# A bidirectional encoder layer: output projection, cross-attention and FFN norm as one tile pipeline

### Which function is being tuned?

```python
h = _rms_norm(x, g_mix_pre)
proj = h @ w_in                                   # 1024 -> 3344
attn_o = _window_attention(aq, ak, av, attn_sink) # 8 heads of 64, 2 kv heads, +-128 tokens
dn_o = _gated_deltanet(dqkv, dgate, dalpha, dbeta, ...)  # 4 heads of 128, both directions
mix = concatenate([attn_o, dn_o], -1) @ w_out     # 1024 -> 1024
x = x + _rms_norm(mix, g_mix_post)
# cross-attention, 4 heads of 256, into the 256 memory tokens
q = _rms_norm(x, g_cross_pre) @ w_cq
k, v = split(_rms_norm(mem, g_mem) @ w_ckv)
p = softmax(q @ k.T * 256 ** -0.5)
x = x + _rms_norm((p @ v) @ w_co, g_cross_post)
# SwiGLU, 1024 -> 2 x 2816 -> 1024
gu = _rms_norm(x, g_ffn_pre) @ w_gate_up
x = x + _rms_norm((silu(gu[..., :2816]) * gu[..., 2816:]) @ w_down, g_ffn_post)
```

### Which lines change?

- The phases from the output projection to the norm ahead of the FFN become one phase of 33 beats. In beat g, tile g has its output projection, tile g-2 is transposed into the queries' input, unit g-6 has its queries made, unit g-9 its scores and softmax, unit g-10 its transposes and values, tile g-14 the cross output projection, and tile g-16 is transposed for the FFN. Every stage has PSUM banks of its own: two for each projection, two for scores and values, one for queries and one for all transposes.
- One buffer mixT of 8 x 2048 holds in turn the mixer's output, the normed input of cross-attention, its output, and the input of the FFN.
- The softmax takes off its maximum. Scores have tokens on the partitions, the exponentials are normalised and then transposed. Roots are made by Ln and Exp.
- The memory's norm, keys and values become a phase ahead of the banded attention.
- In DeltaNet the buffers kgb and gib go from 4 to 2 and are filled six beats later, and of, og and oq go from 2 to 1. w_out and w_cq are loaded from the last unit's third beat.
- w_down is loaded in four pieces during the first half of the FFN's gate and up matmuls.

The diff, cut to its core:

```diff
...
+        kcT = A.alloc("kcT", [128, 8, 256], BF16, top=True)
+        vc = A.alloc("vc", [128, 2, D], BF16, top=True)
+        xm = [A.alloc("xm%d" % i, [128, D], F32) for i in range(2)]
+        memT = A.alloc("memT", [128, 8, 256], BF16)
+        wsm = [A.alloc("wsm%d" % i, [128, 8, 512], BF16) for i in range(2)]
+        norm_c_mem = alloc_norm("c")
+        free_norm("c")
+        A.release("xm0", "xm1", "memT", "wsm0", "wsm1", "cosT", "sinT", "ropeA0", "ropeA1", "ropeB0", "ropeB1")
+        mixT = A.alloc("mixT", [128, 8, S_LEN], BF16, top=True)
...
-        prb = [A.alloc("prb%d" % i, [128, S_LEN], BF16) for i in range(2)]
-        sqb = [A.alloc("sqb%d" % i, [128, S_LEN], BF16) for i in range(2)]
+        prb = [mixT[:, 4 + i, :] for i in range(2)]
+        sqb = [mixT[:, 6 + i, :] for i in range(2)]
...
-        dn_oT = A.alloc("dn_oT", [128, 4, S_LEN], BF16, top=True)
...
-        kgb = [A.alloc("kgb%d" % i, [128, 4, 128], BF16) for i in range(4)]
-        gib = [A.alloc("gib%d" % i, [128, 4, 128], BF16) for i in range(4)]
+        kgb = [A.alloc("kgb%d" % i, [128, 4, 128], BF16) for i in range(2)]
+        gib = [A.alloc("gib%d" % i, [128, 4, 128], BF16) for i in range(2)]
...
-        of = [A.alloc("of%d" % i, [128, 512], F32) for i in range(2)]
-        og = [A.alloc("og%d" % i, [128, 512], F32) for i in range(2)]
-        oq = [A.alloc("oq%d" % i, [128, 512], F32) for i in range(2)]
+        of = A.alloc("of0", [128, 512], F32)
+        og = A.alloc("og0", [128, 512], F32)
+        oq = A.alloc("oq0", [128, 512], F32)
...
+        wcq = A.view("kqT", [128, 8, D], BF16, at=16384)
...
+        gcpre, gcpost, gfpre = (A.alloc("g%d" % i, [128, D], F32, top=True) for i in range(3))
+        etmp2 = A.alloc("etmp2", [128, D], F32, top=True)
+        hb1 = [A.alloc("hb1%d" % i, [128, D], BF16) for i in range(2)]
+        hb2 = [A.alloc("hb2%d" % i, [128, D], BF16) for i in range(2)]
+        mjunk = A.alloc("mjunk", [128, D], BF16)
+        qcb = [A.alloc("qcb%d" % i, [128, 2, 512], BF16) for i in range(4)]
+        Pb = [A.alloc("Pb%d" % i, [128, 4, 256], BF16) for i in range(2)]
+        PTb = [A.alloc("PTb%d" % i, [128, 2, 512], BF16) for i in range(2)]
...
+        h3T = mixT
...
+        MB = 33
+        def on(g, off):
+            return 0 <= g - off < 16
+        TSEQ = []
+        for g in range(MB):
+            TSEQ += [(k_, g - o_) for k_, o_ in (("tp", 10), ("t2", 2), ("t3", 16)) if on(g, o_)]
+        TNO = {x: i for i, x in enumerate(TSEQ)}
...
+            begin(pe, "mem")
+            pe_norm(pe, "c", 2, norm_c_mem)
+            k = 0
+            for q4 in range(2):
+                pe.wait_ge(d_wm0 if q4 == 0 else d_wm1, 16)
+                if q4 == 0:
+                    pe.wait_ge(n_eva, 9)
+                    pe.wait_ge(n_evd, 9)
+                for nn in range(4):
+                    for c in range(8):
+                        ins = pe.matmul(out=bank(k % 8)[:, 0:256], lhsT=wsm[q4][:, c, nn * 128:(nn + 1) * 128], rhs=memT[:, c, :], start=c == 0, stop=c == 7)
+                    ins.then_inc(kv_mm, 1)
+                    k += 1
+            for q4 in range(2):
+                pe.wait_ge(d_wm0 if q4 == 0 else d_wm1, 32)
+                for mt in range(2):
+                    pe.wait_ge(kv_a, k - 7)
+                    for c in range(8):
+                        ins = pe.matmul(out=bank(k % 8), lhsT=memT[:, c, TS[mt]], rhs=wsm[q4][:, c, :], start=c == 0, stop=c == 7)
+                    ins.then_inc(kv_mm, 1)
+                    k += 1
+            pe.wait_ge(kv_mm, 12)
...
-            begin(pe, "oproj")
-            pe.wait_ge(d_wo, 48)
-            for t in range(NT):
-                pe_pair(pe, t, t, lambda c: attn_oT[:, c, TS[t]] if c < 4 else dn_oT[:, c - 4, TS[t]], wo, 8)
-            pe.wait_ge(ep_mm, 16)
...
+            begin(pe, "mid")
+            pe_mid(pe)
...
+        def pe_mid(pe):
+            def tbank(kind, i):
+                n = TNO[(kind, i)]
+                if n:
+                    pe.wait_ge(m_te, n)
+            for g in range(MB):
+                if on(g, 14):
+                    c_ = g - 14
+                    if c_ == 0:
+                        pe.wait_ge(d_wco, 32)
+                    pe.wait_ge(m_oc, 4 * (c_ // 4) + 4)
+                    if c_:
+                        pe.wait_ge(m_s2, c_)
+                    for c in range(8):
+                        for hf in range(2):
+                            ins = pe.matmul(out=bank(2 + hf), lhsT=mixT[:, c, TS[c_]], rhs=wco[:, c, CS[hf]], start=c == 0, stop=c == 7)
+                    ins.then_inc(m_c, 1)
+                if on(g, 10):
+                    u = g - 10
+                    pe.wait_ge(m_pn, u + 1)
+                    tbank("tp", u)
+                    for mt in range(2):
+                        for i in range(4):
+                            ins = pe.transpose(out=bankb(7)[:, 4 * mt + i, :], in_=Pb[u % 2][:, i, TS[mt]], identity=identb)
+                    ins.then_inc(m_tp, 1)
+                if on(g, 9):
+                    u = g - 9
+                    pe.wait_ge(m_qa, u + 1)
+                    pe.wait_ge(m_qv, u + 1)
+                    if u >= 2:
+                        pe.wait_ge(m_oc, u - 1)
+                    for i in range(4):
+                        for dc in range(2):
+                            ins = pe.matmul(out=pbig[2][:, 256 * i:256 * i + 256], lhsT=qcb[u % 4][:, dc, TS[i]], rhs=kcT[:, 2 * (u % 4) + dc, :], start=dc == 0, stop=dc == 1)
+                    ins.then_inc(m_s, 1)
+                if on(g, 6):
+                    u = g - 6
+                    if u == 0:
+                        pe.wait_ge(d_wcq, 16)
+                    pe.wait_ge(m_te, TNO[("t2", 4 * (u // 4) + 3)] + 1)
+                    if u:
+                        pe.wait_ge(m_qv, u)
+                    mid_q(pe, u, 0)
+                if on(g, 0):
+                    if g == 0:
+                        pe.wait_ge(d_wo, 48)
+                    else:
+                        pe.wait_ge(m_s1, g)
+                    for c in range(8):
+                        for hf in range(2):
+                            ins = pe.matmul(out=bank(hf), lhsT=mixT[:, c, TS[g]], rhs=wo[:, c, CS[hf]], start=c == 0, stop=c == 7)
+                    ins.then_inc(m_o, 1)
+                if on(g, 2):
+                    t = g - 2
+                    pe.wait_ge(m_h1, t + 1)
+                    tbank("t2", t)
+                    for c in range(8):
+                        ins = pe.transpose(out=bankb(7)[:, c, :], in_=hb1[t % 2][:, TS[c]], identity=identb)
+                    ins.then_inc(m_t2, 1)
+                if on(g, 10):
+                    u = g - 10
+                    pe.wait_ge(m_te, TNO[("tp", u)] + 1)
+                    pe.wait_ge(m_p, min(16, u + 2))
+                    for dc in range(2):
+                        for mt in range(2):
+                            ins = pe.matmul(out=bank(4 + dc), lhsT=vc[:, mt, TS[2 * (u % 4) + dc]], rhs=PTb[u % 2][:, mt, :], start=mt == 0, stop=mt == 1)
+                    ins.then_inc(m_v, 1)
+                if on(g, 6):
+                    u = g - 6
+                    pe.wait_ge(m_qa, u + 1)
+                    mid_q(pe, u, 1)
+                if on(g, 16):
+                    t = g - 16
+                    pe.wait_ge(m_h2, t + 1)
+                    tbank("t3", t)
+                    for c in range(8):
+                        ins = pe.transpose(out=bankb(7)[:, c, :], in_=hb2[t % 2][:, TS[c]], identity=identb)
+                    ins.then_inc(m_t3, 1)
+            pe.wait_ge(m_t3, 16)
+            pe.sem_inc(ph["pe"], 1)
+        def mid_q(pe, u, dc):
+            for c in range(8):
+                ins = pe.matmul(out=bank(6), lhsT=wcq[:, c, TS[2 * (u % 4) + dc]], rhs=mixT[:, c, CS[u // 4]], start=c == 0, stop=c == 7)
+            ins.then_inc(m_q, 1)
...
+        def act_rms(act, src, col, s_, n):
+            act.activation(out=mjunk, in_=src, func=AF.Square, accum_out=small[:, col:col + 1]).then_inc(s_, 1)
+            act.wait_ge(s_, 3 * n + 1)
+            act.activation(out=small[:, col + 1:col + 2], in_=small[:, col:col + 1], func=AF.Ln, scale=1.0 / D, bias=EPS).then_inc(s_, 1)
+            act.wait_ge(s_, 3 * n + 2)
+            act.activation(out=small[:, col + 1:col + 2], in_=small[:, col + 1:col + 2], func=AF.Exp, scale=-0.5).then_inc(s_, 1)
+        def act_mid(act):
+            for g in range(MB):
+                if on(g, 15):
+                    t = g - 15
+                    act.wait_ge(m_x2, t + 1)
+                    act_rms(act, x1[:, t, :], 24 + 2 * (t % 4), m_n2, t)
+                if on(g, 1):
+                    t = g - 1
+                    act.wait_ge(m_x1, t + 1)
+                    act_rms(act, x1[:, t, :], 8 + 2 * (t % 4), m_n1, t)
+                if on(g, 14):
+                    t = g - 14
+                    act.wait_ge(m_c, t + 1)
```

(234 more changed lines are left out.)

254 lines of the change are left out of this document (42 added, 212 removed).

### Where does the old version spend its time?

How to read it: one execution, slowest core, us unless ns; L and a number is a source line. 1 busy time by engine, 2 the same in 40 slices (tenths; PEclk the granted TensorE clock), 3 DMA queues, 4 the chain that set the end, 5 groups by cost and what they waited for, 6 DMA issues and landing times.

```text
span 1772.0 us, 24338 instructions; the slowest of 8 cores (1758.0 to 1772.0 us)
## 1 busy us (share of the span) xinstructions
PE 1340.8 (76%) x8195; PEld 677.0 (38%) x8195; DVE 587.2 (33%) x904; ACT 690.1 (39%) x1280; POOL 537.1 (30%) x432
## 2 busy tenths in 40 slices
PE   1248766778657669988839449887599999799997
PEld 1123321123223347766614224333344444344443
DVE  2453110001110169999814611344511111121111
ACT  3310035546655459988713611553511111111111
POOL 0013245542221167889717100035000002100012
PEclk9999885569788889999969579998599999899999
DMA  7400230001000000000044351353144411344301
GB/s 159 134 0 8 36 48 1 1 1 24 1 1 0 2 10 3 3 2 3 2 107 143 60 102 29 48 81 74 36 72 72 79 29 60 71 72 83 60 36 60
DMA packets 37812, 80.25 MB, mean 45 GB/s; under 512 B 5018, under 2 KB 20646, under 8 KB 37566
## 3 DMA queue, kind: packets, MB, share of 16 engines
q0 software_dynamic: 26928, 46.44, 16.2%
q1 hardware_dynamic: 10766, 32.27, 5.8%
HBM read 116.54 MB, written 8.59 MB: 71 GB/s over the span
## 4 chain that ended last, share of the span: by engine, by line
PE 63%; ACT 11%; DMA 9%; issue 6%; DVE 6%; POOL 4%; SPq 0%; ACTq 0%; DVEq 0%; POOLq 0%
PE pb L653 17%; PE pb L668 15%; PE pb L461 4%; PE pb L730 4%; PE pb L586 3%; PE pb L843 3%; PE pb L740 3%; DMA arena<-x 2%; ACT arena L359 2%; PE pb L847 2%; PE pb L474 2%; ACT arena L943 2%; DMA arena<-w_gu 2%; DVE arena L379 1%; DMA arena<-w_out 1%
## 5 line engine op out<-in xcount | busy, mean ns | idle before, releaser
L653 PE MATMUL pb<-arena 128*128 128x512 bf16 x1408 | 311.3, 384 | 22.3 <-DMA arena<-w_gu 22.0
L668 PE MATMUL pb<-arena 128*128 128x512 bf16 x1216 | 268.7, 384 | 27.0 <-DMA arena<-w_out 20.8
L653 PEld LDWEIGHTS pb<-arena 128*128 128x128 bf16 x1408 | 137.6, 99 | 195.8 <-issue 39.2
L668 PEld LDWEIGHTS pb<-arena 128*128 128x128 bf16 x1216 | 120.0, 99 | 175.5 <-issue 36.1
L423 POOL TENSOR_TENSOR arena<-arena 128x1024 f32<-128x1024 f32 x48 | 112.7, 2350 | 226.4 <-DVE arena L419 226.3
L1304 DVE TENSOR_TENSOR arena<-pb,arena 128x512 bf16<-128x512 f32 x88 | 56.7, 686 | 277.2 <-ACT arena L1030 277.2
L1030 ACT ACTIVATE arena<-pb 128x512 bf16<-128x512 f32 x88 | 47.8, 595 | 244.7 <-PE pb L653 244.7
L394 PE MATMUL pb<-arena 128*128 128x128 bf16 x400 | 50.6, 306 | 118.0 <-DVE arena L379 118.0
L409 ACT ACTIVATE arena<-pb 128x1024 f32<-128x1024 f32 x48 | 49.2, 1025 | 227.5 <-PE pb L668 227.5
L1100 ACT CAST arena<-pb 128x512 bf16<-128x512 f32 x224 | 126.7, 596 | 18.6 <-PE pb L847 14.2
L1335 DVE TENSOR_TENSOR arena<-pb,arena 128x512 bf16<-128x512 f32 x192 | 125.0, 676 | 6.4 <-PE pb L843 6.1
(11 more groups left out here) (196 smaller groups left out, 2127.5 us busy)
## 6 DMA issues: line engine op xcount, KB each, us to landing
arena<-w_gu POOLq DMA_DIRECT2D x44, 512.0 KB, 6.0
arena<-x SPq DMA_DIRECT2D x32, 512.0 KB, 3.5
out<-arena SPq DMA_DIRECT2D x16, 512.0 KB, 2.7
arena<-w_inr POOLq DMA_DIRECT2D x6, 1024.0 KB, 14.3
arena<-w_dn POOLq DMA_DIRECT2D x3, 1536.0 KB, 24.3
arena<-w_ckv POOLq DMA_DIRECT2D x4, 1024.0 KB, 11.7
arena<-w_cq POOLq DMA_DIRECT2D x2, 1024.0 KB, 9.9
arena<-w_co POOLq DMA_DIRECT2D x2, 1024.0 KB, 11.5
```

The costliest lines, as they stand in the source:

```text
L653: ins = pe.matmul(out=bank(B + 2 * a_ + nn), lhsT=w_[:, c, a_, :], rhs=h3T[:, c, CS[tg * 2 + nn]], start=c == 0, stop=c == 7)
L668: ins = pe.matmul(out=p2[:, CS[hf]], lhsT=lhs(c), rhs=w_[:, c, CS[hf]], start=c == 0, stop=c == nk - 1)
```

### What were the times without the change?

| | us |
|---|---|
| median of 3 runs | 1773.96 (1771.37 to 1778.56) |
| the profiled execution, its own time | 1773.5 |
| its span on the slowest core | 1772.0 |
| spans of the 8 cores | 1758.0 to 1772.0 |
| TensorE matmul busy | 1340.8 (76%) |
| ScalarE busy | 690.1 (39%) |
| VectorE busy | 587.2 (33%) |
| GpSimd busy | 537.1 (30%) |
| mean granted TensorE clock, slowest core | 0.882 |

### Faster or slower?

Run time went up by 4.6%.

The changed kernel took 1858.05 us (median of 4, 1849.96 to 1922.95) against 1773.45 us before. The ratio is 1.0455, with a 95% interval of 1.0411 to 1.0499: some 81 us slower, against the 26 that were forecast. Medians here, this one and those of all runs but e5, still hold executions in which a die ran at a lower clock, which the ratios leave out, and the profile of e4 is of such an execution.

What follows compares the result with a forecast made beforehand. The prediction took the kernel to wait rather than compute between DeltaNet and the first w_gu load. It summed 1774 + 30 (memory) - 28 (loop) + 27 (w_down) = 1803, rounded to 1800 us, range 1745 to 1845.

Steps and rivals of the forecast that it cites:

- About 344 us for the loop against 371.7: DeltaNet's end to first w_gu load: 33 chained beats take about 344 us, against 371.7 for the separate stages before.
- The sixteen full beats: Loop beats 9 to 24: projection, softmax, values, queries and handoffs chain to about 14 us each, 224 together.
- The nine light beats: Loop's first nine beats, only output projection and norm running: about 8 us each, 75 together.
- The end: Loop's last eight beats: about 5.5 us each, 45 together.
- About +30 us for the memory phase: Ahead of attention, with nothing to hide it: norm, 11.2 us of matmuls and a 10.08 us w_ckv load, about +30.
- 27 us for the w_down pieces: FFN: four pieces on w_gu's queue, each landing in about 12 us, cost 8 each for three and 3 for the last.
- DeltaNet unchanged: DeltaNet itself was left unchanged in the forecast, with no time added for it.
- The other side: Loop and FFN: 10 us full beats and stall-free w_down give about 1712 us at most, halfway 1745; faster had chance 0.25.

Runs made afterwards that it cites:

- e5: Changed kernel with TensorE's values last and ScalarE's query copy earlier, plus maximum and exponentials first in VectorE's and ScalarE's beats: 1830.57 us, ratio 1.0319.
- e4: Changed kernel with four weight buffers instead of two in the memory phase, so value loads start with key loads: 1837.06 us, ratio 1.0331.

### Why the prediction had the side right and the size wrong

The kernel was forecast slower, at 1800 us within 1745 to 1845, and took 1858: the main cause is the loop of 33 beats that replaces the phases between DeltaNet and the FFN, and the w_down load that moved with it. With the phases put back, w_down loaded where it was before, and the rest of the change kept, the kernel took 1755.4 us, 1.2% faster than before, while the whole change is 4.55% slower: 101 us. On the slowest cores the two traces put 69.5 in the loop (376.5 us against 307.0) and 32.6 in the FFN.

- **"About 344 us for the loop against 371.7."** This step failed, and by the most: it took 376.5. A beat as a chain of handoffs through four engines was the right mechanism, but its terms were too small. The sixteen full beats, from 9 to 24, were put at 14 us each and 224 together; they took 13.4 to 17.1, and 245.4 together from TensorE's first matmul of beat 9 to that of beat 25. TensorE, idle up to 4.95 us for the exponentials, ran the matmuls behind them at its lower clock, and GpSimd's addition held up VectorE. With only the order changed, so that the second half of the queries no longer stood behind the values and ScalarE's copy of the first half no longer behind the exponentials, the clock in a stretch of full beats was 0.98 instead of 0.82 and the kernel about 31 us faster. The nine light beats were put at 75 (nine of 8 are 72) and took 82.4. The first took 17.5 us to its addition, as VectorE waited for gain loads that ran beside those of w_cq, w_co and x; with that wait and the w_co load moved it was 8.7 us, and the kernel took about 12 less, with intervals that overlap. The other eight took 8.1 each, 8 forecast. The end was put at eight beats of 5.5 us, 45; only seven of them hold work, as the 33rd beat is empty, and they took 48.7.
- **"About +30 us for the memory phase."** This failed too: attention started 47.6 us later on the slowest core, 34 to 53 over the eight. The load was counted about right (11.77 us against 10.08 forecast), but the matmuls were put at 11.2 us, and those in the chain took 5.88 + 10.87, the values in part at the lower clock behind the wait. The drain at the phase's end and a sink load of 5.37 instead of 2.49 us were left out, and so were 5.6 us by which the projection ahead of it ended later. With weight buffers for all four loads the kernel took about 22 us less.
- **"27 us for the w_down pieces."** This held on the slowest core, where the FFN took 28.0 us more, 20.8 of them in TensorE's wait for w_gu (42.8 against 22.0); over the eight cores it was 8 to 34. A piece landed in 16.5 us, not in the 12 forecast. With w_down in eleven small pieces TensorE's wait for w_gu fell from 42.8 to 24.3 us, and the kernel took about 20 less. The timeline shows the order: a w_down piece issued at 1349.13, the w_gu load behind it on the same queue at 1355.52, landed after 13.61 us instead of 6.2. The Trainium skill ("DMA: Bandwidth & Descriptors", section "Queues, rings and completion order") says, of the queues of SyncE and ScalarE, that each DMA engine consumes the descriptors of a ring in their order, though a later one may finish its write first. These loads went over GpSimd's queue, and there the trace agrees: the piece landed 16.5 us after 1349.13, the w_gu load behind it at 1369.13.
- **"DeltaNet unchanged."** From attention to the end of DeltaNet it took 8.4 us more in the changed kernel and 9.0 with the phases put back (661.0 against 652.0); about 2 of them are the last tile, which ran beside the w_out load before. What the rest is was not isolated.
- **The other side** (full beats of 10 us, and w_down pieces that cost nothing) did not come. With the order changed as above and the scores put first in VectorE's and ScalarE's order, beats 9 to 12 fell to 11.0 to 11.4 us, but beats 17 and 18 rose above 20, and the total stayed (ratio 1.0319 to the kernel before, against 1.0282).

Why the phases are faster for nearly the same work: in a phase TensorE runs 256 matmuls in 57.2 us out of four pairs of PSUM banks in turn, and only the norms between leave it idle. In the loop every stage has one set of banks, as all eight are taken, so a stage of the next tile waits for the same stage of this one, and the waits add up around the beat. That the order of the work costs part of it is shown; that the single sets of banks cost the rest is read from the code and the waits, and no run gave a stage a second set.

### What carries over to other kernels?

Before phases are merged into one pipeline, add up one round trip of a beat through all engines in program order, with every single-buffered tile as a link; if it is longer than the fullest engine's work, the merged loop can lose what the phases' rotating banks gave. A matmul that needs nothing of the longest chain should not stand behind one that waits for it, and neither should the copy that frees its bank. A large prefetch on the queue of a double-buffered stream should be cut into smaller pieces: here 0.5 MB instead of 1.5 MB took TensorE's wait from 42.8 to 24.3 us.

### What did the runs show of the hardware?

A VectorE instruction can take several times its own time when GpSimd is adding. The 128x4 scale of the maximum (L1334), by line over the changed kernel (ns min/median/max):

```profile
L1334 DVE TENSOR_SCALAR arena<-arena x16: 169/1272/1290, 1044.6 to 1275.6; 128x4 f32<-128x4 f32 x16
```

Where no addition ran it took 0.17 us, and 1.27 to 1.29 where one had started 1.1 us before it; it then ended with the addition, within 0.03 us. The 128x1024 scale from SBUF took 1.28 us alone and, in the kernel with the scores first, up to 3.31 beside an addition; the same form that reads its tile from PSUM stayed at 1.27 to 1.29. The Trainium skill ("SBUF — State Buffer", section "SBUF: two separate sides") says that VectorE and GpSimd hold a shared pair of SBUF ports exclusively for a whole instruction when VectorE has two SBUF inputs or runs in a two-port mode; with these numbers, the trace agrees.

A wait in front of matmuls cost more than itself: after 4.95 us without work the value and query matmuls ran at a granted clock of 0.50, and after the wait for w_ckv, 8.36 us of it without work on TensorE, the memory's value matmuls took 10.87 us instead of 6.92.
